# An operation scheduler with measured durations and a readiness margin, and a rearranged last block

## The diff under test

The scheduler's model of durations is changed: `HOLD` adjusts how long each engine is held by an operation, `lat` replaces the one latency of 0.1 us between engines, two GpSimd steps of the normalisation go from 0.2 and 0.57 to 0.35 and 0.65 us, the two halo copies from 0.3 to 0.4 us, and the DMA rate is lower for the first 9.5 us. A dependant on an engine other than TensorE is treated as ready later than computed, by a fifth of what it has to its deadline beyond 8 us, at most 3.0 us behind SyncE (its DMAs), 1.5 us before an operation of SyncE and 0.3 us elsewhere (`RISK`). The deadline of an operation that nothing depends on is now at the latest 8 us after TensorE's end. The memset of a corner of the probabilities may go to GpSimd or to VectorE. In the last block, the product with the last conv chunk (chunk 7) of the first tile comes after the other seven chunks of both halves; the last tile is projected in pieces of 512, 256 and 256 columns, with `bn_stats` on each piece in place of the sum and the pass of squares on ScalarE, and its last scaling runs on VectorE for both halves.

```diff
-LAT = 0.1
-DMA_MB = 0.3
+HOLD = {"pe": 0.0, "act": -0.09, "dve": -0.08, "pool": 0.17, "sp": 0.0}
+
+
+def lat(a, b):
+    if b == "pe":
+        return 0.145
+    return 0.16 if "pool" in (a, b) else 0.1
+
+
+DMA_MB = 0.31
 PASSES = 3
+RISK = {"dma": 3.0, "sp": 1.5, "op": 0.3, "share": 0.2, "free": 8.0}
...
-        self._add(eng, fn, reads, writes, us, us + (0.17 if eng == "pe" else 0.0))
+        self._add(eng, fn, reads, writes, us + HOLD[eng], us + (0.17 if eng == "pe" else 0.0))
...
             if not succ[k]:
-                n["alap"] = min(n["alap"], n["at"] + 60.0)
+                n["alap"] = min(n["alap"], n["at"] + 60.0, t + 8.0)
...
-                gap = 0.0 if n["eng"] == "pe" and nd["eng"] == "pe" else nd["lat"] + LAT + (SLACK if n["eng"] == "pe" else 0.0)
+                gap = 0.0 if n["eng"] == "pe" and nd["eng"] == "pe" else (
+                    nd["lat"] + lat(nd["eng"], n["eng"]) + (SLACK if n["eng"] == "pe" else 0.0))
...
-        free = {e: 0.0 for e in ENGS}
+        free = {e: 1.0 for e in ENGS}
...
-            return n["choices"][e][1] if n["eng"] is None else n["us"]
+            return n["choices"][e][1] + HOLD[e] if n["eng"] is None else n["us"]
...
-            end = s + (us if n["eng"] is None else n["lat"])
+            end = s + (us - HOLD[e] if n["eng"] is None else n["lat"])
             if n["mb"] > 0:
-                dmaq = max(dmaq, s + 0.9) + n["mb"] / DMA_MB
+                dmaq = max(dmaq, s + 0.9)
+                dmaq += n["mb"] / (DMA_MB if dmaq > 9.5 else 0.235)
...
-                    ready[m] = max(ready[m], end + LAT)
-                    solid[m] = max(solid[m], end + LAT)
+                    to = nodes[m]["eng"]
+                    r = end + lat(e, to)
+                    if to != "pe":
+                        most = RISK["dma"] if e == "sp" else RISK["sp"] if to == "sp" else RISK["op"]
+                        r += min(most, max(0.0, RISK["share"] * (nodes[m]["alap"] - r - RISK["free"])))
+                    ready[m] = max(ready[m], r)
+                    solid[m] = max(solid[m], r)
...
+    def o_mm(b, t, i, c0, w, chunks, first, last):
+        for n, c in enumerate(chunks):
+            assert (yc_of[c - 4] if c >= 4 else yt_of[c // 2, t]) == b
+            P.op("pe", lambda e, c=c, n=n: e.matmul(
+                mm[i][:, 0:w], lhsT=yT[:, c, t * 128:(t + 1) * 128], rhs=w_out_sb[:, c, c0:c0 + w],
+                start=(first and n == 0), stop=(last and n == len(chunks) - 1)),
+                reads=["w_out%d" % c, ("yT%d_%d" % (c // 2, t)) if c < 4 else "yT%d" % c],
+                writes=["mm%d" % i], us=w / 2400.0 + 0.0024)
+            pos_now[0] += 1
+            pump_pv(3)
+
+    def o_last(b):
+        order = (4, 5, 6, 0, 1, 2, 3, 7)
+        pair = [next_mm(), next_mm()]
+        for hf in range(2):
+            o_mm(b, 0, pair[hf], hf * 512, 512, order[:7], True, False)
+        for hf in range(2):
+            o_mm(b, 0, pair[hf], hf * 512, 512, order[7:], False, True)
+            o_sum(b, 0, hf, pair[hf])
+        ln1_last(b, 0)
+        for t in (1, 2):
+            for hf in range(2):
+                i = next_mm()
+                o_mm(b, t, i, hf * 512, 512, order, True, True)
+                o_sum(b, t, hf, i)
+            ln1_last(b, t)
+        t = TPB - 1
+        s = slot_of(b, t)
+        for k, (c0, w) in enumerate(((0, 512), (512, 256), (768, 256))):
+            i = next_mm()
+            o_mm(b, t, i, c0, w, order, True, True)
+            P.op("dve", lambda e, i=i, c0=c0, w=w: e.tensor_tensor(
+                out=xs[:, s, c0:c0 + w], in0=xs[:, s, c0:c0 + w], in1=mm[i][:, 0:w], op=ALU.add),
+                reads=["mm%d" % i, "xs%d" % s], writes=["xs%d" % s], us=t_dve(w))
+            P.op("dve", lambda e, k=k, c0=c0, w=w: e.bn_stats(
+                out=stats0[:, k // 2, k % 2, :], in_=xs[:, s, c0:c0 + w]),
+                reads=["xs%d" % s], writes=["stats0_%d" % (k // 2)], us=t_dve(w))
+        ln1_end(b, t, s)
+
+    def ln1_end(b, t, s):
+        n = b * TPB + t
+        P.op("dve", lambda e: e.bn_aggr(out=mv0[:, 0, :], in_=stats0[:, 0:2, :, :].rearrange(
+            "p u a b -> p (u a b)")[:, 0:18]),
+            reads=["stats0_0", "stats0_1"], writes=["mv0_0"], us=0.22)
+        P.op("pool", lambda e: e.tensor_scalar(out=rstd0[:, 0:1], in0=mv0[:, 0, 1:2], scalar1=LN_EPS,
+                                               scalar2=None, op0=ALU.add),
+             reads=["mv0_0"], writes=["rstd0_0"])
+        P.op("pool", lambda e: e.tensor_tensor(out=rstd0[:, 0:1], in0=rstd0[:, 0:1], in1=nhalf[:, 0:1], op=ALU.pow),
+             reads=["rstd0_0", "nhalf"], writes=["rstd0_0"], us=0.57)
+        P.op("dve", lambda e: e.scalar_tensor_tensor(
+            out=ybuf[:, t, :], in0=xs[:, s, :], scalar=mv0[:, 0, 0:1], in1=g1bc[:],
+            op0=ALU.subtract, op1=ALU.mult),
+            reads=["xs%d" % s, "mv0_0", "g1bc"], writes=["y%d" % t], us=1.28)
+        for h, nm in ((0, "xa"), (1, "xb")):
+            c = slice(512 * h, 512 * h + 512)
+            P.op("dve", lambda e, c=c: e.scalar_tensor_tensor(
+                out=xs[:, s, c], in0=ybuf[:, t, c], scalar=rstd0[:, 0:1], in1=b1bc[:, c],
+                op0=ALU.mult, op1=ALU.add),
+                reads=["y%d" % t, "rstd0_0", "b1bc", "xs%d" % s], writes=["%s%d" % (nm, s)], us=0.75)
+            P.dma("sp", lambda e, c=c: e.dma_start(out=out_d[n][:, c], in_=xs[:, s, c]), "st%s%d" % (nm[1], t),
+                  reads=["%s%d" % (nm, s)], mb=0.25)
...
-                    P.op("pool", lambda e, sp=sp, c0=c0: e.memset(PT[0:64, sp, :, c0:c0 + 64], 0.0),
-                         writes=rs, us=0.2)
+                    fn = lambda e, sp=sp, c0=c0: e.memset(PT[0:64, sp, :, c0:c0 + 64], 0.0)
+                    P.any_op({"pool": (fn, 0.2), "dve": (fn, 0.2)}, writes=rs)
...
-            reads=rs + ["etab"], writes=rs, us=t_dve(2 * n, 2.0))
+            reads=rs + ["etab"], writes=rs, us=t_dve(2 * n, 2.0) + 0.06)
...
-    run_units([unit_O_last(nblk - 1, t, hf) for t in range(TPB) for hf in range(2)])
+    run_events(pos_now[0] + 1)
+    o_last(nblk - 1)
```

More of the change, by code:

```diff
@@ L536, in ln0_aggr @@
                                                scalar2=None, op0=ALU.add),
-             reads=["mv0_%d" % u], writes=["rstd0_%d" % u])
+             reads=["mv0_%d" % u], writes=["rstd0_%d" % u], us=0.35)
         P.op("pool", lambda e: e.tensor_tensor(out=rstd0[:, u:u + 1], in0=rstd0[:, u:u + 1],
                                                in1=nhalf[:, 0:1], op=ALU.pow),
-             reads=["rstd0_%d" % u, "nhalf"], writes=["rstd0_%d" % u], us=0.57)
+             reads=["rstd0_%d" % u, "nhalf"], writes=["rstd0_%d" % u], us=0.65)
         if b <= 1:
@@ L702, in unit_C @@
             P.op("pool", lambda e: e.tensor_copy(out=ubuf[:, cc % 2, 0:2], in_=halo[:, cc, :]),
-                 reads=["halo%d" % cc], writes=["uh%d" % (cc % 2)], us=0.3)
+                 reads=["halo%d" % cc], writes=["uh%d" % (cc % 2)], us=0.4)
     def unit_zc(b, cc):
@@ L739, in unit_h @@
         P.op("pool", lambda e: e.tensor_copy(out=halo[:, cc, :], in_=ubuf[:, cc % 2, NTB:NTB + 2]),
-             reads=[ur], writes=["halo%d" % cc], us=0.3)
+             reads=[ur], writes=["halo%d" % cc], us=0.4)
         def tap(k, off):
@@ L785, in ln1_stats @@
             out=rstd1[:, t:t + 1], in0=sums[:, t, 3:4], scalar1=1.0 / D, scalar2=LN_EPS, op0=ALU.mult, op1=ALU.add),
-            reads=["ssq%d" % t], writes=["rstd1_%d" % t])
+            reads=["ssq%d" % t], writes=["rstd1_%d" % t], us=0.35)
         P.op("pool", lambda e: e.tensor_tensor(out=rstd1[:, t:t + 1], in0=rstd1[:, t:t + 1],
                                                in1=nhalf[:, 0:1], op=ALU.pow),
-             reads=["rstd1_%d" % t, "nhalf"], writes=["rstd1_%d" % t], us=0.57)
+             reads=["rstd1_%d" % t, "nhalf"], writes=["rstd1_%d" % t], us=0.65)
     def out_tile(b, t):
@@ L824, in build @@
     ybuf = xnT[:, :, :, :].rearrange("p s k c -> p (s k c)").bitcast(F32).rearrange("p (t d) -> p t d", d=D)
-    def unit_O_last(b, t, hf):
+    def o_mm(b, t, i, c0, w, chunks, first, last):
[8 more added lines that the diff above has]
+            pump_pv(3)
@@ L827, in unit_O_last, with o_sum @@
+    def o_sum(b, t, hf, i):
         s = slot_of(b, t)
         xr_ = ["xs%d" % s]
[L829 to L838, removed]
@@ L839, in unit_O_last @@
-        P.op("dve", lambda e, i=i: e.scalar_tensor_tensor(
+        P.op("dve", lambda e: e.scalar_tensor_tensor(
             out=xs[:, s, hf * 512:(hf + 1) * 512], in0=xs[:, s, hf * 512:(hf + 1) * 512], scalar=1.0,
@@ L842, in unit_O_last @@
             reads=xr_ + ["mm%d" % i], writes=xr_ + ["sum%d_%d" % (t, hf)], us=0.8)
-        if hf == 1:
-            ln1_last(b, t)
     def ln1_last(b, t):
```

## The program it belongs to

```python
def short_gated_conv(bg, cg, h, conv_w, conv_b):
    u = cg * h
    up = jnp.pad(u, ((0, 0), (CONV_WIDTH - 1, 0), (0, 0)))
    conv = conv_b + sum(conv_w[i] * up[:, i:i + seq] for i in range(CONV_WIDTH))
    return bg * conv

def mixer_layer(x, w_in, rel_bias, conv_w, conv_b, w_out):
    proj = jnp.einsum('bsd,de->bse', x, w_in)
    q, k, v, z_a, bg, cg, h, z_c = jnp.split(proj, 8, axis=-1)
    # per 64-token chunk: softmax(q k^T / 8 + relative bias) v over 9 chunks of keys
    y_att = chunk_attention(heads(q), heads(k), heads(v), rel_bias) * jax.nn.silu(z_a)
    y_conv = short_gated_conv(bg, cg, h, conv_w, conv_b) * jax.nn.silu(z_c)
    y = jnp.concatenate([y_att, y_conv], axis=-1)
    return jnp.einsum('bse,ed->bsd', y, w_out)

def reference(x, ln0_g, ln0_b, w_in, rel_bias, conv_w, conv_b, w_out, ln_g, ln_b):
    x = layer_norm(x, ln0_g, ln0_b)
    h = mixer_layer(x, w_in[0], rel_bias[0], conv_w[0], conv_b[0], w_out[0])
    return layer_norm(ALPHA * x + h, ln_g[0], ln_b[0])
```

## Where the time went without the edit

| | before |
|---|---|
| time, median of 3 runs (lowest to highest) | 1316.02 us (1315.36 to 1316.21) |
| profiled execution: its own time | 1315.51 us |
| profiled execution: span of the slowest core (all: 1311.1 to 1313.9) | 1313.9 us |
| TensorE matmul busy | 1264.3 us, 96% |
| VectorE busy | 943.1 us, 72% |
| ScalarE busy | 731.4 us, 56% |
| GpSimd busy | 529.5 us, 40% |
| TensorE's share of the chain that ended last | 89% |
| granted TensorE clock, mean of the core | 0.997 |

### Its profile

How to read it: one execution, slowest core, us unless ns; L and a number is a source line. 1 busy time by engine, 2 the same in 40 slices (tenths; PEclk the granted TensorE clock), 3 DMA queues, 4 the chain that set the end, 5 groups by cost and what they waited for, 6 DMA issues and landing times.

```text
span 1313.9 us, 27380 instructions; the slowest of 8 cores (1311.1 to 1313.9 us)
## 1 busy us (share of the span) xinstructions
PE 1264.3 (96%) x8146; PEld 594.9 (45%) x8308; DVE 943.1 (72%) x1671; ACT 731.4 (56%) x1082; POOL 529.5 (40%) x880
## 2 busy tenths in 40 slices
PE   5989999999999999999999999999999999999996
PEld 3434444444444444444444444444444444444443
DVE  2488987858678685876858688585885868676377
ACT  4665555555545565654654556465564565555563
POOL 4555533424343342433524334243443334334244
PEclk9999999999999999999999999999999999999998
DMA  9993313323222331222312323131222313221012
GB/s 290 322 254 113 88 55 93 89 49 89 58 77 79 87 89 25 88 83 73 89 41 73 89 74 96 59 87 41 83 87 73 89 43 89 69 76 49 13 70 73
DMA packets 126001, 117.16 MB, mean 89 GB/s; under 512 B 103200, under 2 KB 103200, under 8 KB 125728
## 3 DMA queue, kind: packets, MB, share of 16 engines
q1 hardware_dynamic: 125856, 115.40, 30.8%
HBM read 57.69 MB, written 33.55 MB: 69 GB/s over the span
## 4 chain that ended last, share of the span: by engine, by line
PE 89%; issue 3%; DMA 3%; DVE 2%; POOL 2%; ACT 1%; SPq 1%; POOLq 0%; DVEq 0%; ACTq 0%
PE mm L646 45%; PE mm L657 17%; PE mm L760 15%; PE pv L967 6%; PE sc L911 5%; DMA cst_sb<-cst 1%; DMA out<-xs 1%; DMA xs<-x 1%; DMA xnT<-xhb 0%; PE mm L833 0%; POOL pvs L985 0%; DVE stats L528 0%; DVE PT L951 0%; ACT xhb L855 0%; POOL rstd L538 0%
## 5 line engine op out<-in xcount | busy, mean ns | idle before, releaser
L646 PE MATMUL mm<-xnT,w_in_sb 128*128 128x512 bf16 x2970 | 709.3, 379 | 9.2 <-DVE tz L710 3.7
L646 PEld LDWEIGHTS mm<-xnT,w_in_sb 128*128 128x128 bf16 x3072 | 285.5, 98 | 300.6 <-issue 29.5
L924 ACT ACTIVATE PT<-sc 128x1024 bf16<-128x1024 f32 (+1 forms) x288 | 275.9, 999 | 115.6 <-PE sc L911 110.9
L657 PE MATMUL mm<-w_in_sb,xnT 128*128 128x512 bf16 x996 | 237.9, 379 | 1.9 <-issue 1.1
L760 PE MATMUL mm<-w_out_sb,yT 128*128 128x512 bf16 x929 | 221.5, 379 | 1.9 <-issue 1.3
L967 PE MATMUL pv<-vA,PT 128*128 128x65 bf16 x2240 | 203.3, 193 | 10.8 <-POOL PT L936 3.8
L967 PEld LDWEIGHTS pv<-vA,PT 128*128 128x128 bf16 x2240 | 150.2, 97 | 126.2 <-issue 18.6
L951 DVE TENSOR_TENSOR PT<-PT,etab 128x512 bf16<-128x512 bf16 (+1 forms) x304 | 123.6, 429 | 95.2 <-POOL PT L936 51.9
L985 POOL TENSOR_TENSOR pvs<-pvs,rden 128x256 f32<-128x256 f32 x128 | 100.7, 786 | 193.3 <-DVE rden L984 152.4
L657 PEld LDWEIGHTS mm<-w_in_sb,xnT 128*128 128x128 bf16 x1024 | 95.4, 98 | 105.7 <-issue 9.5
L766 DVE SCALAR_TENSOR_TENSOR xs<-xs,mm 128x512 f32<-128x512 f32 x120 | 82.2, 685 | 70.1 <-PE mm L760 59.1
(11 more groups left out here) (88 smaller groups left out, 1147.1 us busy)
## 6 DMA issues: line engine op xcount, KB each, us to landing
xs<-x SPq DMA_DIRECT2D x64, 512.0 KB, 3.6
out<-xs SPq DMA_DIRECT2D x60, 512.0 KB, 2.8
xs<-w_in SPq DMA_DIRECT2D x20, 512.0 KB, 12.8
g1bc_sb<-w_in SPq DMA_DIRECT2D x4, 512.0 KB, 12.7
b1bc_sb<-w_in SPq DMA_DIRECT2D x4, 512.0 KB, 12.8
vA<-w_in SPq DMA_DIRECT2D x4, 512.0 KB, 13.1
yT<-ytok SPq DMA_TRANSPOSE x128, 2.3
out<-xs SPq DMA_DIRECT2D x8, 256.0 KB, 2.0
```

The lines of the kernel that those rows point to most:

```text
L646: P.op("pe", lambda e, i=i, kc=kc: e.matmul(mm[i][:, :], lhsT=w_in_sb[:, kc, c0:c0 + 128], rhs=xnT[:, sl, kc, :], start=(kc == 0), stop=(k ...
L657: P.op("pe", lambda e, i=i, kc=kc, t=t, c0=c0: e.matmul(mm[i][:, :], lhsT=xnT[:, sl, kc, t * 128:(t + 1) * 128], rhs=w_in_sb[:, kc, c0:c0 ...
L924: P.op("act", lambda e, x=x, sp=sp, w=w: e.activation(out=PT[:, sp, :, 0:w], in_=sc[x][:, :, 0:w], func=AF.Exp, scale=0.125), reads=["sc%d ...
```

## Forecast, written ahead of the run

The prediction took TensorE to bound the kernel. Gains of 4 us from gaps, 0.4 from the conv product and 1.2 from the tail sum to 5.6, hedged to 5: 1316 - 5 = 1311 us, range 1306 to 1316.5 us.

## Measured

Run time stayed within half a per cent, down by 0.46%.

The kernel after took 1310.05 us (median of 6 runs, 1309.47 to 1311.55) against 1316.17 us before (6 runs, 1315.36 to 1317.17). The ratio is 0.9954, 95% interval 0.9941 to 0.9967: 6.1 us faster, inside the forecast range and 1 us from the forecast 1311.

What follows compares the result with a forecast made beforehand.

Steps and rivals of the forecast that it cites:

- TensorE's gaps: From 33 us to TensorE's last matmul: new order and free memset engine shorten its idle gaps, about 4 us net.
- the conv product: Last block: TensorE's 0.46 us wait for the last conv product, now covered by fourteen matmuls instead of seven, gives 0.4 us.
- the tail: After TensorE's last matmul: new chain without ScalarE's squares or ScalarE-GpSimd scaling, but more on late VectorE, gains 1.2 us.
- the change could only shorten TensorE's gaps and the end: Whole kernel: no matmul columns are removed, so only TensorE's idle gaps and the stretch after its last matmul can shrink.
- the 9.8 us of named waits: TensorE's waits behind GpSimd memset (3.8 us), convolution gate product (3.7) and PV-sum copy (2.3); a third to half goes.
- The new order brings as many late operations as it removes: Rival, mainly VectorE's order: 3 us more gaps against 1 us tail gain, 1318 us; chance of slower by over 0.2%: 0.14.

## Review

### Why the prediction was right

The forecast was 1311 us, by a sum of 4 us from TensorE's gaps, 0.4 us from the conv product and 1.2 us from the tail. The time came out at 1310.05 us. The direction and the total were right. The tail was wrong, and the first term came out 2 us larger than forecast, from other parts than those named; the two errors nearly cancel, and that is luck.

**The cause of the 6 us.** It is the new order of the instructions, from measured durations together with the margin, and the free choice of engine for the memset on top of it. With durations, margin and capped deadlines alone the kernel took 1312.9 us (ratio to before 0.9975, 0.9964 to 0.9986), with all of the change 1310.05 us (0.9954, 0.9941 to 0.9967).

Blocks 1 to 15 became 7.2 us shorter. The records of the six cores on which they are complete account for it in three parts. First, TensorE's waits behind late operations fell by 4.3 us: on core 1 they were 4.8 us (3.8 of them behind GpSimd's memset) and are 0.2 us after. Second, a wait behind a 512-column matmul is recorded 0.16 us too short, because the record of such a matmul lasts 0.38 us and the next one can start after 0.22; with fewer waits that is 0.7 us more. Third, 10 x 0.20 + 0.41 = 2.4 us had no wait in them: in blocks 1 to 14 of the kernel before, a short value matmul stood inside 11 groups of four score matmuls, which then took 0.78 us (ten times) or 0.99 us (once) in place of 0.58 us, and it stands inside none of them after. With the new durations, margin and deadlines alone it already stands inside none. Together that is 7.4 us.

The prediction held that the change could only shorten TensorE's gaps and the end, and so did not look at the order of TensorE's own matmuls.

**"A third to a half of the 9.8 us of named waits, about 4 us net."** Too small by 2 us, and made up otherwise. The named waits went altogether, not by half. Two stretches that the argument left out then moved the total: the start, up to the first projection matmul, became 2.4 us shorter, since VectorE no longer takes a later tile's statistics ahead of the product that releases ScalarE; and block 0, with the step to it, became 3.4 us longer, since TensorE there waits 2.8 to 4.1 us for the affine of block 1's input and 1.7 to 3.7 us for casts of weights. From the start to the last matmul the mean core gained 6.3 us, 0.4 of it the conv product, which leaves 5.9 us against the forecast 4. The tail took 0.5 us where 1.2 us had been counted as a gain, so that the mean span fell by 5.8 us against a sum of 5.6.

**The conv product, 0.4 us.** With the old last block put back, the last block took 71.70 us instead of 71.34; with all memsets on GpSimd besides, 71.91 instead of 71.47. Right.

**The tail, 1.2 us.** Wrong, and it is the step that failed: the new chain has no pass on ScalarE, and was given 1.2 us for it. The stretch after TensorE's last matmul went from 11.04 to 11.51 us, and with the old last block in the new scheduler it was 11.45 us: the pieces are worth nothing. The chain from VectorE's last add to the issue of the last store did become shorter, 5.05 us against 7.16 us before and 8.39 us with the old last block in the new scheduler. But that add now starts 4.10 us after TensorE's last matmul, against 1.50 and 0.69 us, because VectorE is still at work on the tile before. The prediction saw that VectorE was already behind at that point and then counted a gain all the same; the statistics and the whole scaling, taken off ScalarE, are more work for the engine that is behind.

**"The new order brings as many late operations as it removes."** This rival was nearer than the chance given to it. With the margin set to zero the kernel took 1363.6 us: on its slowest core VectorE stood 13 times, 31.8 us in all, before tiles of x that had not landed. With the margin on DMA results only it took 1317.1 us. With the old durations, latencies and DMA rates and the margin it took 1340.9 us, TensorE waiting 18.5 us behind GpSimd's memsets. That loss belongs to the free choice of engine for the memset: this choice alone, put into the kernel before, took 1340.2 us, with 22.6 us of such waits. Whether the margin would help or harm the old durations with all memsets on GpSimd was not tried. Nothing in the profile before showed how near the old order was to this.

**What stays open.** How much of the last 2 to 3 us the memset choice brings: with all memsets back on GpSimd the kernel took 1312.3 us, but the intervals overlap. Whether the durations of single engines or the start-up DMA rate matter most, and what the cap on the last deadlines does, was not tried alone. Nor was it tried to hold the value matmuls out of the score groups in the kernel before, so the 2.4 us for them are read from the records and not from a run of their own. Why block 0 lost was not found either: it takes 68.3 us before and 70.9 us after, 70.6 without the margin, 72.0 with the old durations, and 67.8 with both halves of the scheduler's change taken back.

### What to carry to other kernels

In a statically ordered kernel whose blocks repeat, one wrong guess of the model is repeated with them: the memset choice under the old scheduler cost 2.0 to 2.8 us in each of 10 of the 13 middle blocks. So let the model be right about the engines that it hands work to before giving it a choice, and let no operation that is far from its deadline stand first in a queue at the very moment its DMA should land. Look at the order of the bounding engine's own instructions too: a short matmul in the wrong place costs several times its own length and shows in no list of waits. Before shortening a last tile, look which engine is behind at that point; a shorter chain gives nothing if it starts later by as much. And count every record before reading idle time from it: here a core with 162 missing records showed over 20 us where a complete one showed 9.

### What the runs showed of the hardware

Some of TensorE's longer stalls were paid twice. In the kernel before, TensorE stalls for 2.0 us near 75 us on every core. On core 1 seven 512-column matmuls then started 0.43 us apart, against 0.216 elsewhere, with one of 0.36 us and one of 0.29 us around them, and cost 1.7 us more; on five of the eight cores a stretch at 1.2 GHz follows this stall, on cores 0, 2 and 7 none does. After a stall of 2.75 us in the kernel without the margin, the granted clock was 0.60 for 3.8 us, and after the one of 3.9 us in block 0 of the kernel after (core 1) 0.57 for 4 us, mostly the 1.2 GHz level; after the stall of 3.0 us in the same place on core 3 it was 1.00. The Trainium skill, page "TensorE: Matmul & The Clock Gate", section "Wait — 56ns, not 53.3ns?", gives 426.7 and 215.7 ns between starts of 512-column matmuls at the low and the high clock; the trace agrees. The stall of 1.7 us behind a memset in the kernel before, which ends at 115.3 us on the slowest core, is followed by none of this: the granted clock of the next 3.7 us is 1.00. So in these traces the length of a stall alone does not tell whether it is paid twice.

Two score matmuls on 64 partitions each ran side by side: they start 0.004 us apart, and four with 512 columns take 0.54 us up to the next matmul. A value matmul of 65 columns between the pairs makes it 0.78 us, and one inside a pair 0.99 us, while one behind the group adds 0.04 us.

Some of GpSimd's small operations vary by up to a factor of twelve. In the kernel before, over all cores, the halo copies of 128x2 took 0.18 to 0.19 us when none of VectorE's instructions with two inputs from SBUF ran beside them (191 copies); the 544 that were covered by such instructions for over 90% of their time took 0.18 to 2.25 us, 0.64 in the median. The scaling and adding of epsilon on 128x1 takes 0.19 us at its shortest near the end of the kernel and 0.73 us in the mean of the middle blocks. The lines of the kernel after:

```profile
L800 POOL TENSOR_SCALAR rstd<-sums 128x1 f32<-128x1 f32 x60 | 43.5, 725 | 102.6 <-ACT xhb L796 97.4
```

GpSimd's memset of 64x128, which reads nothing, took 0.20 us every time, in either kernel. The Trainium skill, page "GPSIMD Engine Reference", section "1. Specifications", says that GpSimd shares its SBUF interfaces with VectorE and contends with VectorE instructions that have two SBUF inputs; the trace agrees, for the copies. A model with one duration for such an operation cannot be right for all of them; whether the scheduler's surplus of 0.17 us on GpSimd is what makes up for it was not tried alone.
